# A decoder block on eight cores: the gMLP gate's two products moved from VectorE to GpSimd, the weight casts issued between its blocks

**Profiler page.** The page is one execution under the profiler, slowest core; times in us unless marked ns, Lnnn a source line. Parts: engine busy times, 40 slices in busy tenths (PEclk is TensorE's granted clock), DMA queues, the critical chain, the costliest instruction groups (busy, mean ns, idle before and its releaser), DMA issues.

```text
span 3543.2 us, 47833 instructions; the slowest of 8 cores (3461.9 to 3543.2 us)
## 1 busy us (share of the span) xinstructions
PE 3176.8 (90%) x15459; PEld 1476.6 (42%) x15767; DVE 1505.1 (42%) x2916; ACT 838.0 (24%) x1253; POOL 778.2 (22%) x723
## 2 busy tenths in 40 slices
PE   4998879999836887699799999999999999999998
PEld 2444434444312333244344444444444444444443
DVE  4444341236655432243244555535566663421223
ACT  1121110011133132233013443402445450210010
POOL 0000000000002033244002555500477770000000
PEclk9999989999867998899899999999999999999999
DMA  9698879966753399899936444364555446454343
GB/s 196 134 153 145 147 125 146 135 86 82 116 183 102 111 188 160 161 219 207 238 146 211 165 155 154 146 235 169 190 177 167 136 152 229 159 188 153 146 163 119
DMA packets 191617, 566.31 MB, mean 160 GB/s; under 512 B 10128, under 2 KB 149520, under 8 KB 162320
## 3 DMA queue, kind: packets, MB, share of 16 engines
q1 hardware_dynamic: 62304, 420.59, 35.7%
q0 software_dynamic: 97008, 96.50, 23.8%
q10 hardware_dynamic: 32064, 46.14, 3.9%
HBM read 613.51 MB, written 121.70 MB: 208 GB/s over the span
## 4 chain that ended last, share of the span: by engine, by line
PE 73%; DMA 13%; DVE 6%; issue 4%; ACT 1%; another core or an unknown queue 1%; SPq 1%; DVEq 0%; ACTq 0%; POOL 0%; POOLq 0%
PE ps L856 23%; PE ps L841 21%; PE ps L640 9%; PE ps L650 6%; DMA wring<-wb_ff 4%; PE ps L731 3%; PE ps L758 3%; PE ps L804 3%; PE ps L806 3%; DMA xin<-x_own 2%; DMA MTs<-mst 2%; DMA xin<-x_ext 1%; DMA wring<-wb_out 1%; DMA Qu<-QTs 1%
## 5 line engine op out<-in xcount | busy, mean ns | idle before, releaser
L841 PE MATMUL ps<-h2T,wring 128*128 128x512 bf16 x4016 | 945.9, 381 | 70.3 <-DMA wring<-wb_ff 61.1
L856 PE MATMUL ps<-wring,aT 128*128 128x512 bf16 x4006 | 924.2, 380 | 34.1 <-DMA wring<-wb_ff 29.2
L1481 POOL TENSOR_TENSOR acc<-acc,Pb 128x512 f32<-128x512 f32 (+3 forms) x552 | 620.2, 1124 | 566.7 <-ACT Pb L976 303.8
L1270 DVE SCALAR_TENSOR_TENSOR Tb<-ps,Fqb 128x512 f32<-128x512 f32 (+3 forms) x640 | 415.5, 650 | 660.8 <-PE ps L731 582.6
L841 PEld LDWEIGHTS ps<-h2T,wring 128*128 128x128 bf16 x4096 | 401.1, 98 | 552.0 <-issue 84.7
L856 PEld LDWEIGHTS ps<-wring,aT 128*128 128x128 bf16 x4096 | 399.8, 98 | 506.2 <-issue 41.0
L976 ACT ACTIVATE Pb<-Tb,NEGF 128x512 bf16<-128x512 f32 (+3 forms) x512 | 348.5, 682 | 592.5 <-DVE Tb L1270 537.2
L640 PE MATMUL ps<-hT,W 128*128 128x512 bf16 x2004 | 444.8, 381 | 6.2 <-issue 2.3
L650 PE MATMUL ps<-W,hT 128*128 128x512 bf16 x1490 | 352.5, 389 | 4.0 <-issue 1.3
L1371 DVE TENSOR_TENSOR x<-ps,x 128x512 f32<-128x512 f32 x256 | 176.3, 689 | 372.0 <-PE ps L856 370.8
L1344 DVE TENSOR_TENSOR aT<-rtmp 128x512 bf16<-128x512 f32 x256 | 228.1, 891 | 213.2 <-ACT rtmp L1038 213.1
(11 more groups left out here) (127 smaller groups left out, 1617.7 us busy)
## 6 DMA issues: line engine op xcount, KB each, us to landing
wring<-wb_ff SPq DMA_DIRECT2D x128, 2048.0 KB, 8.9
wb_ff<-w_ff POOLq DMA_DIRECT2D x32, 2048.0 KB, 37.0
wring<-wb_out SPq DMA_DIRECT2D x16, 2048.0 KB, 21.0
W<-w_in POOLq DMA_DIRECT2D x10, 2048.0 KB, 30.2
xin<-x_ext SPq DMA_DIRECT2D x16, 1024.0 KB, 10.0
xin<-x_own SPq DMA_DIRECT2D x16, 1024.0 KB, 11.4
x<-x_own SPq DMA_DIRECT2D x4, 4096.0 KB, 17.3
out<-ost ACTq DMA_DIRECT2D x12, 1024.0 KB, 5.3
```

The lines of the kernel that those rows point to most:

```text
L841: ins = e.matmul(ps[n % 2][:], lhsT=slot[:, c, j * 128:(j + 1) * 128], rhs=h2T[:, c, :], start=(c == 0), stop=(c == KC - 1))
L856: ins = e.matmul(ps[6 + n % 2][:], lhsT=aT[fg % 2][:, c, b * 128:(b + 1) * 128], rhs=slot[dg][:, c, 0:512], start=(c == 0), stop=(c == 15))
L1270: e.scalar_tensor_tensor(out=Tb[g % NTB][:, 0:N], in0=ps[PS_S[s_no["S", g] % 2]][:, 0:N], scalar=SCALE, in1=Fqb[u % 2][:, c0:c0 + N], op0= ...
L1481: e.tensor_tensor(out=acc[u % 2][:, c0:c0 + N], in0=acc[u % 2][:, c0:c0 + N], in1=pb, op=ALU.add).then_inc(s_acc, 1)
```

**Starting point.**

| what | value |
|---|---|
| time, median of 3 runs | 3545.69 us |
| the profiled execution | 3544.71 us |
| span of its slowest core (core 2) | 3543.2 us |
| spans of the 8 cores | 3461.9 to 3543.2 us |
| busy: TensorE, VectorE, ScalarE, GpSimd | 90%, 42%, 24%, 22% |
| TensorE busy and clock, 860 to 900 us (gMLP, tiles 1 and 2) | 39.76 of 40 us, 1.00 |
| TensorE busy and clock, 960 to 1000 us (gMLP, end of tile 3) | 13.92 of 40 us, 0.66 and 0.62 |
| the eight casts of `cast(8, w_after["z1"] + 4, 8)` issued at | 736.56, 764.19, 792.24, 821.16, 850.08, 885.75, 914.67, 945.19 us |
| wait of `projections_over` for the last store of `mst` | 5.5 us |
| DMA share, 940 to 960, 960 to 980, 980 to 1000 us | 0.81, 0.38, 0.00 |

**Task.**

```python
def chunked_spatial_gating(zu, zv, ln_g, ln_b, w_s, b_s):
    u = gelu(zu)
    v = layernorm(gelu(zv), ln_g, ln_b)            # over 1024 channels
    v = v.reshape(B, nc, CHUNK, 8, 128)            # chunks of 128 tokens
    mix = einsum('hts,bcshd->bcthd', tril(w_s), v)
    mix = mix + b_s.T[None, None, :, :, None]
    return (u.reshape(B, nc, CHUNK, 8, 128) * mix).reshape(B, S, 1024)

h = rmsnorm(x, norm_mix_g)
z = h @ w_in                                       # q, k, v, f, u, v of the gMLP
merged = concat([rmsnorm(forgetting_attention(q, k, v, log_f), attn_out_g),
                 rmsnorm(gm, gmlp_out_g)])
x = x + merged @ w_out
x = x + relu(rmsnorm(x, norm_ffn_g) @ w_ff1) ** 2 @ w_ff2
out = rmsnorm(x, norm_final_g)
```

**Change tried.** In the gMLP stage VectorE keeps the layernorm and the addition of the bias (`t1`). The products with `uT` and with `ggcol`, four instructions a block, are issued by GpSimd, with the waits for u and for the store of `mst`. GpSimd's last eight casts are issued one in every second block, ahead of that block's products, with the same thresholds of TensorE's groups.

```diff
@@ block.vector, gate_u(g) @@
-                t, b = g // 4, g % 4
-                if b == 0:
-                    e.wait_ge(s_evA, use_cnt[use_no["u", t, NPG - 1, 3]])
-                    if t >= 1:
-                        e.wait_ge(s_mst, 16 * t)
-                    else:
-                        e.wait_ge(s_vst, 16 * NT)
                 for hh in range(2):
                     bank = 7 if hh == 0 else PS_F
                     e.wait_ge(s_mix, 2 * g + hh + 1)
...
                     e.tensor_tensor(out=t1[hh][:], in0=ps[bank][:].rearrange("p (j t) -> p j t", j=4), in1=bsb[:, hh * 4:(hh + 1) * 4, :],
                                     op=ALU.add).then_inc(s_t1, 1)
-                for hh in range(2):
-                    e.wait_ge(s_t1, 2 * g + hh + 1)
-                    e.tensor_tensor(out=t1[hh][:], in0=t1[hh][:], in1=uT[t % 2][:, hh * 4:(hh + 1) * 4, b * 128:(b + 1) * 128], op=ALU.mult).then_inc(s_gm, 1)
-                for hh in range(2):
-                    e.wait_ge(s_gm, 2 * g + hh + 1)
-                    e.tensor_tensor(out=mst[:, hh * 4:(hh + 1) * 4, b * 128:(b + 1) * 128], in0=t1[hh][:],
-                                    in1=ggcol[:, hh * 4:(hh + 1) * 4].unsqueeze(2).to_broadcast([128, 4, 128]), op=ALU.mult).then_inc(s_mw, 1)
@@ block.gpsimd @@
+            def gate_u(g):
+
+                t, b = g // 4, g % 4
+                if b == 0:
+                    e.wait_ge(s_evA, use_cnt[use_no["u", t, NPG - 1, 3]])
+                    if t >= 1:
+                        e.wait_ge(s_mst, 16 * t)
+                    else:
+                        e.wait_ge(s_vst, 16 * NT)
+                for hh in range(2):
+                    e.wait_ge(s_t1, 2 * g + hh + 1)
+                    e.tensor_tensor(out=t1[hh][:], in0=t1[hh][:], in1=uT[t % 2][:, hh * 4:(hh + 1) * 4, b * 128:(b + 1) * 128], op=ALU.mult).then_inc(s_gm, 1)
+                for hh in range(2):
+                    e.wait_ge(s_gm, 2 * g + hh + 1)
+                    e.tensor_tensor(out=mst[:, hh * 4:(hh + 1) * 4, b * 128:(b + 1) * 128], in0=t1[hh][:],
+                                    in1=ggcol[:, hh * 4:(hh + 1) * 4].unsqueeze(2).to_broadcast([128, 4, 128]), op=ALU.mult).then_inc(s_mw, 1)
...
-            cast(8, w_after["z1"] + 4, 8)
+            for g in range(N_SSQ):
+                if g % 2 == 0:
+                    cast(1, w_after["z1"] + 4 + 4 * g, 1)
+                gate_u(g)
```

**Effect.** Change in run time: +0.69%.

The changed kernel took 3574.47 us (median of 20 runs), the kernel before 3543.28 us (20 runs). The ratio is 1.0069, with a 95% interval of 1.0050 to 1.0087: slower by some 24 us. The profiled execution took 3557.92 us; its slowest core, core 7, has a span of 3556.4 us, 13.2 us above the profiled one of before.

The account below looks back on a forecast made before the run. TensorE was taken to bound the kernel until about 940 us, then tile 3's chain through the last-but-one mst store and VectorE's layernorms and gates. -2 + 8 + 1 = +7 over 3545; predicted 3551 us, 8 in 10 between 3536 and 3568.

Parts of the forecast that it names:

- the term that made the forecast a loss, 8 us for the last store: End of the gMLP stage: last cast still moving when the last store starts; loads behind it start 8 us later.
- a store that the forecast had left unchanged: Store of mst issued beside a cast, landing at 967.4 us: expected to stay slow, at 18.0 us.
- VectorE's freed time takes 5.4 us off the chain, net 2 us: Tile 3, after the store landing at 967.4 us: two blocks' products leave VectorE's chain; later gates reduce the gain.
- a GpSimd product takes about 1.2 us: Each block's four products on GpSimd: about 1.2 us each, estimated from its f32 addition of 1.26 us; 4.8 us a block.
- The 1 us for later stores: Later stores of each tile, with casts standing behind the products of the block before: 1 us added.
- a store beside a cast stays slow: First cast of a tile goes out beside the store of mst, so those stores stay at 25.2 and 18.0 us.
- the moved wait, which the forecast said would bring little: VectorE's 31.8 us of waits for stores: little gain, since ScalarE's squares still wait for the same product, z and u behind.
- the last cast holds the last store up by 8 us: Last cast, at about 985 us behind gate 13, still moves when the last store starts; loads and Qu wait 8 us later.
- The forecast 14 us: Duration of the last store of mst beside the last cast: some 14 us, against 5.5 us on an idle DMA.

**Why the prediction was right in its direction and wrong in its reasons.**

**The outcome.** Forecast were 3551 us (from a sum of +7 over 3545, which would give 3552), with 3536 to 3568 as the range, and 96% for within 2%. By the ratio the time is 1.0069 x 3543.3 = 3568 us: slower, within 2%, at the range's upper edge. The median of all 20 runs, 3574.5 us, lies above it. The loss is over three times the one forecast. The direction was partly luck: the term that made the forecast a loss, 8 us for the last store, did not occur (5.0 us against 5.6 before on the slowest cores), and a store that the forecast had left unchanged made the loss instead.

**The main cause is the place of the casts.** Each cast stands behind a block's products, so only one of the eight is issued ahead of block 0's instead of two, and one more falls into the crowded end of the stage. With the products on GpSimd, seven casts put back at their old times and the eighth some 9 us earlier still, the kernel took 1.0007 times the time before (0.9986 to 1.0029). With one cast put back ahead of block 0 and one late cast dropped, it took 1.0006 when the dropped one was the last, and 0.9995 when it was the one behind block 9. Products on VectorE and late casts gave 0.9996 in one session and 1.0068 (1.0027 to 1.0109) in another.

**Where it shows.** In the profile the cost is in the third store of mst, that of tile 2. It is issued in the same microsecond as a cast. The cast before that one, issued behind block 9 and 3 to 9 us ahead of the first loads for attention, took 24 to 56 us to land. On the five cores where it had 17 us or more still to go, the third store took 26.3 to 33.6 us; where it had 3.6 us to go, 17.1; on the two where it had landed, 6.1 and 10.5. Before, the store took 14.0 to 18.6. With the cast behind block 9 taken away (and put ahead of block 0) the store took 5.4 to 9.2 us on all eight cores. Between the slowest cores of the two profiles it makes 15.6 us; a tail longer by 2.2 us adds to it, a first store issued earlier takes 4.1 off, and the spans differ by 13.2.

**Step: VectorE's freed time takes 5.4 us off the chain, net 2 us.** Wrong. The forecast counted VectorE's four products out of a chain that ran through VectorE alone. With them gone the chain runs in a ring: VectorE adds the bias, GpSimd multiplies, ScalarE squares and only then does the gelu of z, and the layernorm waits for that. The layernorms of the last two blocks start (start us, us) on the slowest core of the changed kernel at

```profile
982.13 1.29 DVE L1211 BATCH_NORM_STATS2 bnst<-gv 128x6 f32<-128x512 f32 x2 [26.42 <-ACT gv L897]
...
994.63 1.29 DVE L1211 BATCH_NORM_STATS2 bnst<-gv 128x6 f32<-128x512 f32 x2 [3.13 <-ACT gv L897]
```

12.5 us apart, and on that of the kernel before at

```profile
971.52 1.29 DVE L1211 BATCH_NORM_STATS2 bnst<-gv 128x6 f32<-128x512 f32 x2
...
983.43 0.69 DVE L1211 BATCH_NORM_STATS2 bnst<-gv 128x6 f32<-128x512 f32 x1
```

11.9 us apart, with no wait. The tail behind the third store became 2.2 us longer (34.0 us against 31.8), not 2 shorter. With ScalarE's squares issued a block later it was 30.4 us instead of 34.0.

**Step: a GpSimd product takes about 1.2 us.** Right, a little high: 1152 and 1036 ns, together 4.4 us a block where 4.8 was forecast. The 1 us for later stores was right in size too: from the first of the eight casts to the first store it took 1.4 us more. The Trainium skill (GPSIMD Engine Reference, Engine selection) puts two-input elementwise work on GpSimd at about twice VectorE's time; here it is 1152 against 684 ns, 1.7 times.

**Step: a store beside a cast stays slow.** Wrong for the first two, and the third did not stay at 18 us. A store issued in the same microsecond as a cast landed in 5 to 10 us on all cores for the first, and on six of eight for the second, against 12.8 to 27.6 before, where the cast had gone out 4 to 7 us ahead. On the other two cores the second store took 20.0 and 23.3 us, and there the earlier cast was still moving. On the six quick cores it took 115.7 us from the first store to the third, as on cores 4 to 7 before; cores 0 to 3 had exceeded that by 2 to 14 us. So the moved wait, which the forecast said would bring little, did bring something, and the third store took it back. On most cores that store meets a cast already under way and the loads for attention as well. The Trainium skill (DMA: Bandwidth & Descriptors, Queues, rings and completion order) says that each DMA engine takes turns between the queues that have work, packet by packet. By that rule a store that starts before the cast's packets flow goes nearly alone, and the traces agree: 5.4 us so, 25.2 us beside a cast that is moving. In the first case, on core 2, 907 of the store's 1,040 packets had started 3.7 us after its issue and none of the cast's; in the second, on core 2 of the kernel before, 383 packets of the cast and none of the store's started in the first 4.1 us.

**Step: the last cast holds the last store up by 8 us.** Wrong. The cast did go out at 958 to 995 us, near the forecast 985, but it landed in 14 to 20 us, before the last store was issued or within 3 us of it, and that store still took 4.2 to 6.0 us. The forecast 14 us did not come about in any of the runs; the nearest is another order: with the seventh cast moved a block later, the last store took 5.8 to 12.3 us and the ratio was 1.0043.

**What stays open.** Why the same cast takes 24 us on one core and 56 on another, and how much of it is the piece it carries: with two pieces exchanged it took 16 to 45 us and the ratio was 1.0041 (1.0012 to 1.0070). The profile pair shows 13 us of the 24 us by which the runs differ; the others have no trace. How much the late casts cost without GpSimd's products is open between nothing and the whole loss. And the products' own cost, 1.4 us ahead of the first store and 2.2 us behind the third, some 0.1% together, is below what the intervals resolve.

**What to carry to other kernels.**

An instruction that issues a transfer has a place in its engine's order like any other: put behind work that waits, it moves, and the question is what is on the DMA queues when it comes out there. Count the slots that are left for the transfers before the next phase loads its own data; here one more in the slot ahead of block 0, and one fewer behind it, was worth the whole 0.7%. And time taken off an engine counts only if the chain ran through that engine alone; a product handed to a third engine can turn it into a ring whose length is the new period, here 12.5 us against 11.9.

**What the runs showed that was not expected.**

- The order of issue within a few microseconds decides how a store fares, as long as no earlier cast is moving: in the same microsecond as a cast of 2 MB, 1 MB landed in 5 to 10 us; 4 to 7 us behind it, in 13 to 28 us.
- What an earlier cast does to a store issued together with the next one shows on the second store of mst, which in nine of the eleven profiled executions had a cast issued beside it. On the 61 cores where the cast before had landed it took 4.3 to 9.9 us, on the 11 where that cast was still moving 10.1 to 28.7 us.
- GpSimd's products did not slow the casts: with the products on GpSimd and seven of the casts at their old times, the fifth and sixth of the eight landed in 16 to 26 us on the eight cores, against 15 to 29 before.
- A long wait on one core need not show in the time: a third store of 33.1 us left its core at 3528.6 us, under another core's 3531.2.
